# Ranking and row tables made as the expert stage opens, and the row buffers cleared by ScalarE, in a two-layer decoder step with grouped top-2 experts

**Trace summary.** One profiled execution on the slowest core, in us unless ns is written; L12 is line 12 of the kernel. 1 busy time (PEld: TensorE's weight loads), 2 busy tenths in 40 slices (PEclk: granted clock), 3 DMA queues, 4 the chain that ended last, 5 costly groups with the idle time before them and its releaser, 6 DMA issues. The chain is left out here.

```text
span 1139.8 us, 10672 instructions
## 1 busy us (share of the span) xinstructions
PE 922.5 (81%) x3736; PEld 533.4 (47%) x3736; DVE 453.9 (40%) x1030; ACT 175.9 (15%) x453; POOL 224.8 (20%) x277
## 2 busy tenths in 40 slices
PE   5999999999999737799828999991897489998900
PEld 5744466676666422331613454540886234544400
DVE  0033244434311468767762421114847524211138
ACT  2101113222300520000100111112101001111120
POOL 0034122411222022324201222211211011212102
PEclk9999999999999965799658999996578589999965
DMA  7213436864855074433807799985821177999543
GB/s 270 94 44 139 166 134 228 286 220 169 305 194 174 14 230 183 126 105 118 290 12 260 276 336 365 360 301 185 276 84 49 35 272 244 352 363 357 213 161 114
DMA packets 117387, 230.96 MB, mean 203 GB/s; under 512 B 11440, under 2 KB 78568, under 8 KB 116678
## 3 DMA queue, kind: packets, MB, share of 16 engines
q1 hardware_dynamic: 107126, 208.25, 52.8%
q0 software_dynamic: 10208, 22.02, 5.2%
HBM read 216.92 MB, written 64.02 MB: 246 GB/s over the span
## 5 line engine op out<-in xcount | busy, mean ns | idle before, releaser
L341 PE MATMUL banks<-expert_w_a,xT 128*128 128x512 f32 x576 | 259.0, 603 | 1.2 <-ACT glu_gate L511 1.2
L341 PEld LDWEIGHTS banks<-expert_w_a,xT 128*128 128x128 f32 x576 | 152.4, 270 | 89.3 <-issue 46.6
L554 DVE TENSOR_TENSOR qk_rows<-banks,b_in_chunk 128x512 f32<-128x512 f32 x24 | 16.6, 692 | 190.4 <-PE banks L341 97.9
L1781 POOL DMA_INDIRECT results<-moe_results,result_rows x34 | 34.6, 1018 | 258.7 <-DVE moe_results L1718 156.6
L1706 DVE TENSOR_TENSOR moe_gated<-moe_silu,banks 128x256 f32<-128x256 f32 (+1 forms) x34 | 12.5, 366 | 180.9 <-ACT moe_silu L1662 139.2
L1588 PE MATMUL banks<-expert_w_a,moe_rowsT 128*128 128x512 f32 x160 | 74.7, 622 | 8.2 <-issue 6.0
L1588 PE MATMUL banks<-expert_w_b,moe_rowsT 128*128 128x512 f32 x160 | 72.4, 606 | 3.0 <-issue 2.4
L642 POOL TENSOR_TENSOR rope_parts<-qk_rows,constants 128x128 f32<-128x128 f32 x24 | 17.3, 722 | 205.6 <-DVE qk_rows L554 205.6
L1775 POOL DMA_INDIRECT moe_rows<-rows,token_rows x36 | 35.8, 996 | 104.6 <-DVE moe_rows L1721 55.9
L1582 PE MATMUL banks<-constants,moe_rows 128*128 128x128 f32 (+1 forms) x272 | 35.1, 275 | 25.0 <-DMA moe_rows<-rows,token_rows 25.0
L484 ACT ACTIVATE probs<-scores,neg_max 128x128 f32<-128x128 f32 (+1 forms) x96 | 39.8, 415 | 96.0 <-DVE neg_max L572 96.0
(11 more groups left out here) (324 smaller groups left out, 1338.2 us busy)
## 6 DMA issues: line engine op xcount, KB each, us to landing
expert_w_a<-in_moe_w SPq DMA_DIRECT2D x48, 1024.0 KB, 11.7
expert_w_b<-in_moe_w SPq DMA_DIRECT2D x48, 1024.0 KB, 11.5
expert_w_a<-in_w_in SPq DMA_DIRECT2D x10, 2048.0 KB, 8.5
out_s_attn<-in_cache_attn_w SPq DMA_DIRECT2D x8, 2044.0 KB, 18.3
expert_w_a<-in_cache_attn_w SPq DMA_DIRECT2D x32, 256.0 KB
join_results<-results SPq DMA_DIRECT2D x16, 512.0 KB
q_broadcast<-sample_q SPq DMA_DIRECT2D x8, 512.0 KB
rows<-h SPq DMA_DIRECT2D x8, 512.0 KB
```

Source lines behind the costliest of these rows:

```text
L341: last = pe.matmul(bank(k, u % 2), tile_cols(kk, c // 3, t), W[:, (c + 1) % 2, kk], start=kk == 0, stop=kk == KT - 1)
L554: dve.tensor_tensor(dst, bank(k, u % 2), bias[:, c % 2], ALU.add).then_inc(proj_taken, 1)
L1781: pool.indirect_dma_start(out=out, out_offset=bass.IndirectOffsetOnAxis(ap=rows, axis=0), in_=Y[:, slot, 0:n], in_offset=None, bounds_chec ...
```

**Starting point.**

| | us |
|---|---|
| time, median of 3 runs | 1140.7 (1139.51 to 1142.73) |
| the profiled execution's own time | 1141.57 |
| its span in the profile | 1139.8 |
| first expert stage: first clear on VectorE starts | 587.28 |
| first expert stage: turned rows of pass 0 ready, VectorE and ScalarE keep them | 595.53 |
| first expert stage: SyncE issues the first load of the third expert | 599.73 |
| first expert stage: up of pass 1, 16 matmul instructions, start and length | 606.46, 7.13 |
| first expert stage: ScalarE copy of 128x512, activation of 128x256 | 0.59, 0.38 |
| second expert stage: first clear on VectorE starts | 896.13 |
| second expert stage: first weight load after the opening issued | 908.36 |

**Reference program.**

```python
def moe_ffn(h, router_w, router_bias, w1, w3, w2):
    n, t, d = h.shape
    tok = h.reshape(n * t, d)
    scores = jax.nn.softmax(jnp.dot(tok, router_w), axis=-1)
    sel = scores + router_bias
    ...
    _, eidx = lax.top_k(jnp.where(emask, sel, -jnp.inf), TOP_K)
    gate = jnp.take_along_axis(scores, eidx, axis=-1)
    gate = gate / gate.sum(-1, keepdims=True)
    combine = (jax.nn.one_hot(eidx, N_EXPERTS) * gate[..., None]).sum(1)
    a = jnp.einsum('md,edf->mef', tok, w1)
    b = jnp.einsum('md,edf->mef', tok, w3)
    g = jax.nn.silu(a) * b * combine[..., None]
    return jnp.einsum('mef,efd->md', g, w2).reshape(n, t, d)
```

**Modification.** VectorE makes both tables at the opening of the stage, ahead of keeping the rows of pass 0. ScalarE clears the four row buffers, by multiplying constants by 0.0.

```diff
@@ ScalarE's program
+        for i in range(NW):
+            act.mul(XG[:, i], k.cst[:, 0:D], 0.0).then_inc(cleared, 1)
         act.wait_ge(x_turned, 1)
         keep_x(P).then_inc(x_kept, 1)
@@ VectorE's program
-        for i in range(NW):
-            dve.memset(XG[:, i], 0.0).then_inc(cleared, 1)
+        ch = Chain(dve, k.dve_chain)
+        ch.n = k.dve_n
+        ch.link(plan.experts(dve, ch))
+        dve.engine_nop().then_inc(ordered, 1)
+        plan.rows(dve, ch).then_inc(planned, 1)
         dve.wait_ge(x_turned, 1)
         keep_x(P).then_inc(x_kept, 1)
-        ch = Chain(dve, k.dve_chain)
-        ch.n = k.dve_n
-        plan.experts(dve, ch).then_inc(ordered, 1)
         for j, (w, R, _) in enumerate(passes):
...
             keep_g(R).then_inc(gT_kept, 1)
-            if j == 0:
-                plan.rows(dve, ch).then_inc(planned, 1)
             if j == 2:
                 plan.extras(dve, ch).then_inc(further_ready, 1)
```

**After the run.** New time over old: 0.9892, so faster.

| | before | after |
|---|---|---|
| time, median (lowest to highest), 4 runs each, us | 1141.72 (1139.51 to 1143.54) | 1130.37 (1124.93 to 1130.75) |
| ratio of the runs, 95% interval | | 0.9892 (0.9853 to 0.9931) |
| span of the profiled execution, us | 1139.8 | 1128.9 |
| mean granted clock of TensorE | 0.871 | 0.873 |

The account below looks back on a forecast made before the run. TensorE was taken to bound both expert stages. Stalls 10.0 plus clock 4.6 minus clearing 0.6 gave 14 us saved, so 1127 us, between 1122 and 1134.

Parts of the forecast that it names:

- The stalls go, 10.0 us: Ahead of turning the rows of pass 2: earlier gathers remove TensorE's waits of 4.87 and 5.13 us, 10.0 us together.
- The clock behind the stall, 4.6 us: Turning pass 2's rows and the down matmuls return from half clock to full, saving 2.3 us a stage, 4.6 in both.
- The tables end ahead of the rows of pass 0: At each stage's opening: ranking and row tables, begun at 587.28, end near 593.5, before VectorE is first needed at 595.53.
- The way to a slower kernel: Function table load, late tables and delayed pass 2 gathers cost each opening 2 us, stall stays: 1145 us; slower, chance 0.03.
- ScalarE's clears cost 0.6 us: Ahead of the first gather: ScalarE clears a buffer in about 1.0 us against VectorE's 0.91, losing some 0.3 us per stage.
- Weight loads 4 us earlier, so no new wait takes the stall's place: In the expert stages: weight loads start about 4 us earlier, so no wait for weights should replace the stall.
- The gather landed so late because it ran "beside the weight loads": Before the change, pass 2's gather, issued at 610.84, landed 7.6 us later, beside weight loads begun at 599.73.

**Why the prediction was right, and where its sum was off.**

The main cause of the faster kernel is one wait in each of the two expert stages. Before, TensorE stood still for 4.87 and 5.13 us ahead of turning the rows of pass 2, because their gather could be issued only when VectorE had made the row tables, which it did behind the gating of pass 0. With the tables made at the opening of the stage the gather goes out 20 us before it is needed, and both waits are gone. With the row tables alone put back (ranking and weight loads early, ScalarE clearing) stalls of 2.91 and 2.43 us returned and 7.1 us of gain were left, since the earlier loads let the late gather land 2.0 and 2.7 us sooner; with the weight loads alone put back to their old time the kernel kept the whole gain (1130.11 us against 1141.99).

- The stalls go, 10.0 us: right. Idle time ahead of turning gathered rows fell from 25.0 to 14.1 us in the page, and the 14.1 are the first gathers of the two stages.
- The clock behind the stall, 4.6 us: right. Turning the rows and the down matmuls took 1.97 and 4.98 us (1.97 and 5.33 in the second stage) and now take 1.04 and 3.60 in either stage, a gain of 2.31 and 2.66 us, 4.97 together. That it was the stall that took the clock down was only argued when predicted; it is shown by the kernel before with 4.46 us of unread matmuls put into the stall: the rows came as late, turn and down took 1.09 and 3.60 us at a granted clock of 1.00 instead of 0.65. The Trainium skill's page "TensorE: Matmul & The Clock Gate", Part 1, says that a gate halves the array's clock when it has been idle; this trace agrees, with 0.77 in the stall and 0.65 behind it.
- The tables end ahead of the rows of pass 0: right. They took 5.9 us and ended 2.03 us before VectorE was needed. The way to a slower kernel that the prediction named, with ScalarE loading a function table first and the tables running late, did not come about: that load of 1.28 us still stands behind ScalarE's copy of the rows (at 598.28). The early end of the tables hangs on the clears having left VectorE: with VectorE clearing first, TensorE waited 2.26 and 2.66 us for it instead of 0.78.
- ScalarE's clears cost 0.6 us: wrong, by its sign. ScalarE took 3.90 us for four buffers, 0.975 us for one (its rows read 1.04 us each and overlap), VectorE began its clears 1.08 us apart (587.28, 588.36), and the first turn now begins 7.01 and 7.00 us after the last cast of the stage before, where it took 7.56 and 7.35. The opening is 0.9 us shorter in both stages together; 0.13 us in each is the gather's earlier issue, the rest its quicker landing, whose cause was not tried. VectorE's 0.91 us had been compared with ScalarE's whole instruction, without the 0.16 us between two clears.
- Weight loads 4 us earlier, so no new wait takes the stall's place: right. They start 4.4 and 3.3 us earlier after the opening, and nothing waits for weights ahead of pass 2, even with the loads put back. Later in each stage TensorE does wait for weights, though the prediction had it idle little there apart from its waits for rows. The profile puts these stretches down to "issue", but at each of them the semaphore that the weight transfers raise reached the count that TensorE waits for 0.08 to 0.10 us before TensorE went on. They add up to 10.4 us over both stages before the change, after it, and with the loads put back, so they took nothing from the gain. One of them before, and the same one after:

```profile
722.29 7.11 PE L1588 MATMUL banks<-expert_w_b,moe_rowsT 128*128 128x512 f32 x16 [1.27 <-issue]
```

```profile
720.02 7.11 PE L1588 MATMUL banks<-expert_w_b,moe_rowsT 128*128 128x512 f32 x16 [1.64 <-issue]
```

- The gather landed so late because it ran "beside the weight loads": right. With the loads 4 us earlier and the gather as late, it landed in 5.66 and 5.19 us instead of 7.63 and 7.89; with only the clearing moved, and the loads late, it took 7.65 and 7.54. The Trainium skill's page "DMA: Bandwidth & Descriptors", section "Issuing engines are not separate DMA queues", says that transfers issued by different engines run on the same DMA engines and interleave; the shorter landing agrees with it.

The sum was 14 us, for 1127 us; the time fell by 11.35 us, to 1130.37, with an interval of 7.9 to 16.8 us. The 14 us lie inside this interval, so the time alone shows no term to be wrong. In the trace the terms together were, if anything, too small: from the last cast before a stage to the turn of the gated result of pass 1 the kernel is 7.12 and 8.82 us faster, 15.9 in both, which is 10.0 for the stalls, 5.0 for the clock behind them and 0.9 for the shorter opening. What did not hold is a step that the prediction did not state: that the rest of the kernel stands still. In the profiled executions 4.4 of these 15.9 us were given back at two places. The first expert stage opens 2.69 us later (588.66 against 585.97, by that last cast), behind code that the change doesn't touch; of this, 1.44 us are one stretch of 24 matmul instructions of the first layer's output projection, which took 13.27 us at a granted clock of 0.79 against 11.83 us at 0.89; 0.74 us had been lost ahead of it, and the cause of that and of the rest is open. Before, and after:

```profile
494.13 11.83 PE L842 MATMUL banks<-expert_w_a,mixT 128*128 128x512 f32 x24
```

```profile
494.87 13.27 PE L842 MATMUL banks<-expert_w_a,mixT 128*128 128x512 f32 x24
```

And the up of pass 4 of the first stage took 8.83 us at a granted clock of 0.81 against 7.13 at 1.00, with the same 0.27 us of idle time before it. Before, and after:

```profile
646.97 7.13 PE L1588 MATMUL banks<-expert_w_b,moe_rowsT 128*128 128x512 f32 x16 [0.27 <-DVE moe_rowsT L1702]
```

```profile
642.54 8.83 PE L1588 MATMUL banks<-expert_w_b,moe_rowsT 128*128 128x512 f32 x16 [0.27 <-DVE moe_rowsT L1704]
```

The first of the two may be chance, but that is not shown. Over seven profiles of seven kernels the same cast lies between 585.90 and 589.82 us: at 588.04 to 589.82 in the three with both tables early, at 585.90 to 586.59 in three of the four others, and at 589.25 in the fourth, which had both stalls and only the clearing moved. That the clock differs between executions of one kernel is on record: of 18 runs of the kernel before, the eleven with a mean granted clock of 0.865 to 0.869 took 1141.95 to 1145.97 us and the seven with 0.871 to 0.873 took 1137.84 to 1141.57 us; of the four runs of the changed kernel, the one of 1124.93 us had 0.877, the three of 1130.23 to 1130.75 us had 0.870 to 0.873.

The second is open. The up of pass 4 took 8.83 us in five of the six stages that had both tables early: in both stages of the changed kernel, in both with the weight loads put back, and in one of the two where VectorE clears ahead of early tables. It did so in two of the eight other stages: in one of the kernel before and in one of the kernel with only the clearing moved, but in none with the row tables put back or with matmuls in the stall. Shortly ahead of it, in turning the gated result of pass 3, TensorE waits 1.5 us for VectorE in both stages of all seven kernels, so that wait alone does not decide it. Whether an opening without a stall makes this dip likelier can't be said from one profile of each.

**What to carry to other kernels.**

A stall of TensorE can cost more than its length: look at the matmuls just behind it, and add what they take above the same matmuls at full pace (here 2.3 to 2.7 us behind stalls of about 5 us). When a wait ends with a transfer, ask what released the transfer's issue; small index work that stands in program order behind a pass can often be made while its engine waits for the first data, if it ends before that data is there. Idle time that a profile puts down to no wait can still be one: here 10.4 us of it ended as a weight transfer landed. A profile's saving at the place of the change and the saving in time can differ by what the clock does elsewhere: compare the stretch as well as the whole.

**What the runs showed of the hardware that was not expected.**

- Five matmuls on constants whose result nobody reads, put into a wait, made the old kernel faster: 1135.69 us against 1143.42, though the wait itself ended no earlier.
- ScalarE cleared four buffers of 128x1024 float32 in a row in 3.90 us, 0.975 us each, though its single rows read 1.04 us; VectorE's memsets read 0.91 us and followed each other at 1.08 us. The engine whose row was longer was the quicker one over four clears.
- Executions of one and the same kernel spread by several us (1137.84 to 1145.97 over 18 runs of the kernel before), and identical code reached the first expert stage at times up to 3.9 us apart, so a change of 2 us in each of two stages, as ScalarE's clearing is by the trace, did not show in medians of four and five runs.
